# Rotary turn of q and k: ScalarE copies the tiles out of PSUM, VectorE turns them by one product of 528 columns and a sum

## The chip, the cores and the metric

The kernel runs on one core of one Trainium2 chip. The time is device microseconds of one launch. Its engines work side by side, each through its own list of instructions, and wait for each other by semaphores: TensorE (PE, with its weight loads as PEld), VectorE (DVE), ScalarE (ACT), GpSimd (POOL) and SyncE (SP), which here only starts DMAs. Matmul results land in PSUM, in eight banks; everything else lies in SBUF, 128 partitions wide.

## The reference

One step of a decoder of two layers on 256 prompt tokens and 8 sample tokens (264 columns). Each layer adds three gated branches (a state-space branch, a retention branch, a convolution branch) and a feed-forward part, dense in the first layer and of 8 experts in the second. The change touches the retention branch's queries and keys, four heads of 128 channels each:

```python
def rotary(x, pos):
    half = RET_DK // 2
    freqs = ROPE_BASE ** (-jnp.arange(half, dtype=jnp.float32) / half)
    ang = pos[:, None] * freqs[None, :]
    cos = jnp.cos(ang)[None, :, None, :]
    sin = jnp.sin(ang)[None, :, None, :]
    x1 = x[..., :half]
    x2 = x[..., half:]
    return jnp.concatenate([x1 * cos - x2 * sin, x2 * cos + x1 * sin], axis=-1)
...
    qh = rotary(q.astype(f32).reshape(bsz, seq_len, RET_HEADS, RET_DK), pos)
    kh = rotary(k.astype(f32).reshape(bsz, seq_len, RET_HEADS, RET_DK), pos) * (RET_DK ** -0.5)
```

Each head's 128 channels are turned in pairs: the first 64 rows of a tile need the other 64 rows, and the other way round.

## The kernel before

Activations stand with channels on the partitions and the 264 tokens as columns. Every weight matrix is streamed in blocks of 128 x 128, eight to a chunk of 128 x 1024, through a ring of five slots. Products are made exact by parts: ScalarE rounds a chunk to its high part (`high_weights`, L1140), VectorE subtracts it to get the low part (`low_weights`, L1509), and TensorE makes three matmuls for each block (L673 to L675). A tile of the combined input projection takes one chunk, 24 matmuls.

The lists of all engines are written out by hand. In each layer TensorE's order is: four tiles cb, ca and zs, four q, four k, eight v (L758), then transposes of v and of the turned k (L767, L774), the scores, outputs and states of the four heads (L785 to L804), and then the gates and the other branches. Tile results rotate over seven PSUM banks; `full(key)` waits until TensorE has filled a tile, `freed(key)` is the semaphore that says that it has been read out, `evicted_by_act(key)` and `evicted_by_dve(key)` wait for that. Each of these helpers first issues the splits of the weight chunks up to two ahead of the tile it names. So the splits lie among the other work of ScalarE and VectorE, in a fixed order, and TensorE waits for the low part of a chunk (`low_done`) before it uses it.

VectorE turns the q and k tiles at L1693 to L1711. For each it has three products straight out of PSUM (L1706): the whole tile by the cosines, and either half of the rows, read from one half of the partitions and written to the other, by the sines; then a wait for its own last product (`link`) and the sum into `qT` or `kT` (L1532 through the helper `add`), which frees the bank. The keys' factor is the scalar of the products. `rope` holds both tables, [128, 2, 264]; `tmp` [128, 2, 264] holds the two products. Before this stretch stand convolution steps of the conv branch (`conv_ops`, L1635 and L1640), four in each zs tile; behind it, in the eight v tiles, VectorE runs the split and two (layer 0) or three (layer 1) more steps a tile, then the k-decay product (L1722) on the transposed keys, which TensorE waits for ahead of the scores.

ScalarE copies out the tiles cb, zs and v; between zs and v it has only the weight splits and one DMA issue. `gate` [128, 2, 264] is its buffer for the sigmoid gates later in the layer. GpSimd builds the state-space matrices of the layer meanwhile, in groups of eight products (`sliced`, L2125), ends with `gb_ready` (L2195), starts state loads, and makes a small product `dd` into `gate` (L2203, in the trace under its helper's line L2110) ahead of its wait for the four states (L2206); behind this wait it loads two more states, makes the turns (`first_turns`, `more_turns`), and stores the kernel (L2229). In layer 0 it is busy with this through the q, k and v tiles; in layer 1 the groups were made earlier, during the dense feed-forward part.

SyncE issues the loads, among them that of the decay table into the place of `rope` (L600), after the last k tile is turned.

Of the kernel before, what the change touches and what calls it, by code (L numbers as in the profile page):

```python
# [23 lines left out]
P = 128  # L24
# [4 lines left out]
T = SEQ + NS  # L29
# [6 lines left out]
HEADS = 4  # L36
# [193 lines left out]
def build(nc, a):  # L230
# [8 lines left out]
    ACT = mybir.ActivationFunctionType  # L239
    ALU = mybir.AluOpType  # L240
# [6 lines left out]
    with ExitStack() as ctx:  # L247
# [11 lines left out]
        def sem(name):  # L259
            return ctx.enter_context(nc.semaphore(name))  # L260
# [11 lines left out]
        gate = sb("gate", [P, 2, T])  # L272
        tmp = sb("tmp", [P, 2, T])
# [16 lines left out]
        rope = table[:, 0:2 * T].rearrange("p (w t) -> p w t", w=2)  # L290
# [20 lines left out]
        qT = zone[:, 4248:5304].rearrange("p (h t) -> p h t", h=HEADS)  # L311
        kT = zone[:, 5304:6360].rearrange("p (h t) -> p h t", h=HEADS)
# [182 lines left out]
        s_out = [sem(f"s_out{b}") for b in range(4)]  # L495
        st_out = sem("st_out")
        qs_ready = sem("qs_ready")
        cn_ready = sem("cn_ready")
        masked_v = sem("masked_v")
        gelu_done = sem("gelu_done")  # L500
# [36 lines left out]
        def at(key):  # L537

            return bank[PLACE[key] % NBANK]

        def out_of(key):

            return evicted[PLACE[key] % NBANK], PLACE[key] // NBANK + 1

        def freed(key):
            return evicted[PLACE[key] % NBANK]
# [31 lines left out]
        def _(sp):  # L578
# [13 lines left out]
            for n in range(2, N_CHUNKS):  # L592
                if n >= RING:

                    sp.wait_ge(mm_done, CHUNK_DONE[n - RING])
                sp.dma_start(weights(n, ring), a["weights"][n]).then_inc(loaded[n % RING], 16)
                for l in range(DEPTH):
                    if n == CHUNK_OF[(l, "v", 3)] + RING:

                        sp.wait_ge(*out_of((l, "k", 3)))  # L600
                        sp.dma_start(decay, a["decay"]).then_inc(table_in, 16)
                for l in range(DEPTH):
                    step = n - RING - CHUNK_OF[(l, "k", 0)]
                    if step == 0:

                        sp.wait_ge(zscr_out, 16 * (l + 1))
                        sp.wait_ge(xin_zero, 1)
                    if 0 <= step < S // 2:
                        for i in (2 * step, 2 * step + 1):
                            sp.dma_start(xin[S - 1 - i:P:S, :, 0:NC], zg[:, :, i * NC:(i + 1) * NC]).then_inc(xin_in, 16)  # L610
                    if step == S // 2:
                        sp.dma_start(xin[S - 1:P:S, :, NC:NC + NS], zg[:, :, SEQ:T]).then_inc(xin_in, 16)
                        sp.dma_start(xin[0:P:S, :, NC + NS:NC + 2 * NS], zg[:, :, SEQ:T]).then_inc(xin_in, 16)
                if n == CHUNK_OF[(0, "gl", 0)] + RING:

                    sp.wait_ge(h_ready, 1)
                    sp.dma_start(rope, a["rope"]).then_inc(table_in, 16)
# [7 lines left out]
            l = DEPTH - 1  # L625
            sp.wait_ge(mm_done, DONE[(l, "xt", 5)])
            sp.dma_start(g_fin, a["gfin"]).then_inc(g_fin_in, 16)
            for i in range(3):
                lo, n = UT[i]
# [19 lines left out]
            for i in range(3):  # L649
                lo, n = UT[i]  # L650
                sp.dma_start(xfin[0:n, i, :], x_rows[lo:lo + n, :]).then_inc(x_back[i], 16)
            for i in range(3):
                lo, n = UT[i]
# [6 lines left out]
        def _(pe):  # L660
# [89 lines left out]
            for l in range(DEPTH):  # L750
# [11 lines left out]
                for i in range(4):  # L762
                    it, half = i // 2, i % 2
                    pe.wait_ge(*out_of((l, "v", 4 * half + 3)))
                    out = open_tile((l, "vt", i))
                    for m in range(4):
                        mm = pe.transpose(out[:, m * P:(m + 1) * P], vT[:, 4 * half + m, it * P:(it + 1) * P], ident[:, :])  # L767
                    mm.then_inc(mm_done, 1)
                pe.wait_ge(*out_of((l, "k", 3)))
                pe.wait_ge(qs_ready, l + 1)  # L770
                for i in range(2):
                    out = open_tile((l, "kt", i))
# [17 lines left out]
                for h in range(HEADS):  # L790
                    if h + 1 < HEADS:
                        scores(h + 1)
                    out = open_tile((l, "ou", h))
# [8 lines left out]
                    out = open_tile((l, "st", h))  # L802
# [5 lines left out]
                for half in range(2):  # L808
                    out = open_tile((l, "vs", half))
# [3 lines left out]
                out = open_tile((l, "ks", 0))  # L813
# [7 lines left out]
                for i in range(8):  # L821
                    out = open_tile((l, "win", i))
# [20 lines left out]
                for i in range(4):  # L843
                    out = open_tile((l, "si", i))
# [150 lines left out]
            l = DEPTH - 1  # L995
# [133 lines left out]
        def _(act):  # L1129
# [52 lines left out]
            for l in range(DEPTH):  # L1182
# [19 lines left out]
                for m in range(4):  # L1202
                    evicted_by_dve((l, "zs", m))
                act.dma_start(zscr.rearrange("(m p) t -> p m t", p=P), sigb[:, :, :]).then_inc(zscr_out, 16)
                for m in range(KD):
                    copy_out((l, "v", m), vT[:, m, :], at((l, "v", m))[:, 0:T])

# [285 lines left out]
        def _(dve):  # L1493
            order = [0]

            def link(ins):

                order[0] += 1
                ins.then_inc(dve_order, 1)
                dve.wait_ge(dve_order, order[0])  # L1500
# [12 lines left out]
            def full(key):  # L1513

                low_weights(CHUNK_OF[key] + 2)
                dve.wait_ge(mm_done, DONE[key])

            def evicted_by_act(key):
                low_weights(CHUNK_OF[key] + 2)
                dve.wait_ge(*out_of(key))  # L1520
# [10 lines left out]
            def add(out, x, y):  # L1531
                return dve.tensor_tensor(out, x, y, ALU.add)  # L1532
# [140 lines left out]
            for l in range(DEPTH):  # L1673
# [16 lines left out]
                    conv_ops(l, "zs")  # L1690
                dve.wait_ge(table_in, 16 * (2 * l + 1))

                for n in range(8):  # L1693
                    name, h = ("q", n) if n < 4 else ("k", n - 4)
                    to = qT if n < 4 else kT
                    w = 0 if n < 4 else 2
                    key = (l, name, h)
                    full(key)
                    if n > 0:
                        prev = (l, "q", n - 1) if n <= 4 else (l, "k", n - 5)  # L1700
                        evicted_by_act(prev)

                    s = 1.0 if n < 4 else P ** -0.5

                    def turned(out, x, y):
                        return dve.scalar_tensor_tensor(out=out, in0=x, scalar=s, in1=y, op0=ALU.mult, op1=ALU.mult)  # L1706

                    turned(tmp[:, 0, :], at(key)[:, 0:T], rope[:, 0, :])
                    turned(tmp[0:64, 1, :], at(key)[64:P, 0:T], rope[64:P, 1, :])
                    link(turned(tmp[64:P, 1, :], at(key)[0:64, 0:T], rope[0:64, 1, :]))  # L1710
                    add(to[:, h, :], tmp[:, 0, :], tmp[:, 1, :]).then_inc(freed(key), 1)  # L1711
                dve.wait_ge(*out_of((l, "q", 3)))
                dve.tensor_copy(qm[:, :, 0:NS * NS:NS + 1], qT[:, :, SEQ:T]).then_inc(qs_ready, 1)
                for m in range(8):
                    low_weights(CHUNK_OF[(l, "v", m)] + 2)
# [384 lines left out]
        def _(pool):  # L2100
            order = [0]

            def link(ins):

                order[0] += 1
                ins.then_inc(pool_order, 1)
                pool.wait_ge(pool_order, order[0])

            def mul(out, x, y):
                return pool.tensor_tensor(out, x, y, ALU.mult)  # L2110
# [33 lines left out]
            for l in range(DEPTH):  # L2144
# [54 lines left out]
                if l > 0:  # L2199
                    pool.wait_ge(mm_done, DONE[(l - 1, "dn", 7)])  # L2200
                pool.dma_start(xs_rows[:, 0:(TAPS - 1) * 4 * NS], a["convst"][l]).then_inc(conv_state_in, 16)
                few = [GP, G, GP]
                mul(dd, ident[0:GP, 0:GP].unsqueeze(1).broadcast_to(few), dskip[:, l, :].unsqueeze(2).broadcast_to(few)  # L2203
                    ).then_inc(dd_ready, 1)
                for h in range(HEADS):
                    pool.wait_ge(*out_of((l, "st", h)))  # L2206
                for b in range(2, 4):
                    pool.dma_start(states[b], a["sret"][l, b]).then_inc(s_in[b], 16)
                def first_turns():
# [216 lines left out]
```

## Time and profile before

| what | us |
|---|---|
| median of 3 runs | 1939.75 (1938.56 to 1941.22) |
| the profiled execution | 1934.72 |
| its span, first to last instruction | 1932.9 |
| PE busy | 1840.0 (95%) |
| DVE busy | 1542.4 (80%) |
| ACT busy | 1194.6 (62%) |
| POOL busy | 346.4 (18%) |
| PE's share of the chain that ended last | 54% |

The page's busy times are sums over stages of very different kinds: the expert loops of layer 1 take the second half of the span, with the DMA engines busy nine tenths and more, while the two layers' mixers, in which the change lies, have GpSimd busy in some slices and idle in others. A share of the whole says little about one stretch, so the rows below are taken from the stretches of the q, k and v tiles: about 74 to 131 us in layer 0 and 625 to 670 us in layer 1.

### The profile page before, as it was taken

How to read it: one execution, taken by the hardware profiler on the slowest of the kernel's cores; microseconds unless marked ns; L12 is line 12 of the kernel's file. 1: busy time of each engine (PE TensorE's matmuls, PEld its weight loads, DVE VectorE, ACT ScalarE, POOL GpSimd, SP SyncE). 2: the span in 40 equal slices, each digit the busy share in tenths (PEclk: the TensorE clock that was granted, in tenths of full speed). 3: DMA queues.
4: the chain of work that ended last, by engine and by line, in shares of the span. 5: the costliest groups of instructions: out<-in, count | busy, mean ns of one | idle time of the engine just before them, and what ended most of it. 6: DMA issues, size and time to landing. Idle time of an engine off the chain costs nothing.

```text
span 1932.9 us, 31436 instructions
## 1 busy us (share of the span) xinstructions
PE 1840.0 (95%) x11751; PEld 1552.6 (80%) x11751; DVE 1542.4 (80%) x1758; ACT 1194.6 (62%) x1274; POOL 346.4 (18%) x441
## 2 busy tenths in 40 slices
PE   7789989899999999999999999999999999999995
PEld 6788989899999988898677777777777777777774
DVE  6988886656647868865788888888888988888886
ACT  4236646544444465554777777677686776767775
POOL 7974100079800041000000000000000000000000
PEclk8899999999999999999899999999999999999998
DMA  5447544455554656546699999999999999999996
GB/s 189 141 152 230 189 153 156 140 198 181 197 176 167 187 153 222 172 163 255 248 364 372 370 372 375 358 373 377 349 385 358 374 377 354 377 364 365 381 364 239
DMA packets 106562, 527.50 MB, mean 273 GB/s; under 512 B 21879, under 2 KB 23319, under 8 KB 62519
## 3 DMA queue, kind: packets, MB, share of 16 engines
q1 hardware_dynamic: 96727, 489.80, 68.5%
q0 software_dynamic: 8688, 35.35, 6.3%
q8 instruction: 63, 1.03, 0.2%
q10 hardware_dynamic: 1056, 1.08, 0.2%
q14 instruction: 28, 0.23, 0.0%
HBM read 505.69 MB, written 20.50 MB: 272 GB/s over the span
## 4 chain that ended last, share of the span: by engine, by line
PE 54%; DVE 5%; issue 3%; ACT 2%; DMA 0%; DVEq 0%; POOL 0%; ACTq 0%; POOLq 0%
PE bank L673 17%; PE bank L675 17%; PE bank L674 17%; DVE s5m_parts L2040 2%; PE bank L1081 1%; ACT zone_parts L1442 1%; DVE ring_parts L1509 1%; DVE s5m L1529 1%; PE bank L1026 0%; PE bank L706 0%; PE bank L1113 0%; DMA x_rows<-work 0%; DVE zone L1640 0%; PE bank L904 0%; PE bank L900 0%
## 5 line engine op out<-in xcount | busy, mean ns | idle before, releaser
L2040 DVE TENSOR_TENSOR s5m_parts<-s5m,ring_parts 128x2048 fp32r<-128x2048 f32 x228 | 519.0, 2286 | 73.2 <-ACT ring_parts L1442 72.0
L1442 ACT ACTIVATE ring_parts<-s5m 128x2048 fp32r<-128x2048 f32 x228 | 432.0, 1917 | 83.3 <-DMA s5m<-in_experts 83.1
L1509 DVE TENSOR_TENSOR ring_parts<-ring,ring_parts 128x1024 fp32r<-128x1024 f32 x238 | 310.6, 1312 | 170.3 <-ACT ring_parts L1140 169.1
L673 PE MATMUL bank<-uT_parts,ring_parts 128*128 128x264 f32 x1312 | 384.4, 293 | 43.8 <-DVE ring_parts L1509 27.6
L674 PE MATMUL bank<-uT_hi,ring_parts 128*128 128x264 f32 x1312 | 378.1, 288 | 0.0
L675 PE MATMUL bank<-uT_hi,ring_parts 128*128 128x264 f32 x1312 | 377.3, 288 | 0.0
L1140 ACT ACTIVATE ring_parts<-ring 128x1024 fp32r<-128x1024 f32 x238 | 250.9, 1056 | 188.1 <-PE bank L675 152.4
L673 PE MATMUL bank<-s5m_parts,work_parts 128*112 128x512 f32 x896 | 359.3, 401 | 2.0 <-DVE table_parts L2032 2.0
L2040 DVE TENSOR_TENSOR s5m_parts<-s5m,zone_parts 128x2048 fp32r<-128x2048 f32 x112 | 255.4, 2286 | 52.4 <-ACT zone_parts L1442 52.4
L673 PEld LDWEIGHTS bank<-uT_parts,ring_parts 128*128 128x128 f32 x1312 | 252.9, 193 | 51.5 <-issue 50.1
L675 PE MATMUL bank<-ring_parts,work_parts 128*112 128x512 f32 x640 | 254.3, 397 | 0.0
L674 PEld LDWEIGHTS bank<-uT_hi,ring_parts 128*128 128x128 f32 x1312 | 253.6, 193 | 0.2
L674 PE MATMUL bank<-ring_parts,table_parts 128*112 128x512 f32 x640 | 253.4, 396 | 0.0
L675 PEld LDWEIGHTS bank<-uT_hi,ring_parts 128*128 128x128 f32 x1312 | 252.3, 192 | 0.0
L1442 ACT ACTIVATE zone_parts<-s5m 128x2048 fp32r<-128x2048 f32 x112 | 212.9, 1915 | 30.2 <-DMA s5m<-in_experts 29.4
L673 PEld LDWEIGHTS bank<-s5m_parts,work_parts 128*112 128x112 f32 x896 | 156.7, 175 | 51.3 <-issue 2.1
L673 PE MATMUL bank<-s5m_parts,zone_parts 128*112 128x512 f32 x448 | 177.1, 395 | 0.0
L673 PE MATMUL bank<-zone_parts,ring_parts 128*128 128x264 f32 x496 | 144.4, 291 | 2.7 <-DVE ring_parts L1509 2.1
L674 PEld LDWEIGHTS bank<-ring_parts,table_parts 128*112 128x112 f32 x640 | 113.1, 177 | 36.1
L675 PEld LDWEIGHTS bank<-ring_parts,work_parts 128*112 128x112 f32 x640 | 112.2, 175 | 37.2
L2284 POOL TENSOR_TENSOR work<-work 128x1 f32<-128x1 f32 x8 | 16.0, 2001 | 549.9 <-ACT work L1479 275.5
L1466 ACT ACTIVATE s5m<-bank 112x512 f32<-112x512 f32 x56 | 33.5, 598 | 127.9 <-PE bank L675 127.8
(351 smaller groups left out, 3101.2 us busy)
## 6 DMA issues: line engine op xcount, KB each, us to landing
s5m<-in_experts SPq DMA_DIRECT2D x340, 1024.0 KB, 6.5
ring<-in_weights SPq DMA_DIRECT2D x238, 512.0 KB, 3.3
work<-in_sret POOLq DMA_DIRECT2D x8, 512.0 KB, 5.4
zone<-in_sret POOLq DMA_DIRECT2D x8, 512.0 KB, 4.5
out_ret_s<-work POOLq DMA_DIRECT2D x8, 512.0 KB, 4.7
s5m<-kscr POOLq DMA_DIRECT2D x2, 2048.0 KB, 13.8
out_ret_s<-zone POOLq DMA_DIRECT2D x8, 512.0 KB, 6.6
xT<-in_xT SPq DMA_DIRECT2D x1, 1056.0 KB, 5.1
```

The lines of the kernel that those rows point to most:

```text
L673: pe.matmul(out, left[0], right[1], start=first, stop=False)
L674: pe.matmul(out, left[1], right[0], start=False, stop=False)
L675: return pe.matmul(out, left[0], right[0], start=False, stop=last)
L1081: mm = pe.transpose(bank[b][:, x * CAP:(x + 1) * CAP], hm[0:CAP, t % 2, x * P:(x + 1) * P], ident[0:CAP, 0:CAP])
L1140: act.activation(weights_hi(c), weights(c, ring), ACT.Copy).then_inc(high_done, 1)
L1442: act.activation(high_slot(c), slot(c, s5m), ACT.Copy).then_inc(high_done, 1)
L1466: act.activation(hm[0:CAP, t % 2, :], bank[t % 2][0:CAP, :], ACT.Silu).then_inc(evicted[t % 2], 1)
L1509: dve.tensor_tensor(weights(c, ring_parts), weights(c, ring), f32(weights_hi(c)), ALU.subtract).then_inc(low_done, 1)
L1529: return dve.tensor_tensor(out, x, y, ALU.mult)
L2040: dve.tensor_tensor(slot(c, s5m_parts), slot(c, s5m), f32(high_slot(c)), ALU.subtract).then_inc(low_done, 1)
L2284: pool.tensor_tensor(turn[:, 0:1], turn[:, 1:2], turn[:, 2:3], ALU.add).then_inc(pool_turn, 1)
```

## The change

ScalarE gets, between its zs and v tiles, three copies for each q and k tile: either half of the rows to the other half's place in the second part of a buffer, and the whole tile to the first part, with the keys' factor as the scale; the last copy frees the bank. The buffers are `tmp` and `gate` in turn, and a copy waits until the tile two before it has been turned (new semaphore `rope_done`). VectorE multiplies the buffer's 528 columns in place by both tables, and sums the two parts. The sine table's sign is exchanged on the host. Since `gate` is now in use until the last k tile is turned, GpSimd's product `dd` moves behind the wait for the states. Those who waited for the bank of the last k tile (SyncE's decay load, TensorE's transposes) wait for `rope_done`.

```diff
@@ SyncE
-                        sp.wait_ge(*out_of((l, "k", 3)))
+                        sp.wait_ge(rope_done, 2 * HEADS * (l + 1))
                         sp.dma_start(decay, a["decay"]).then_inc(table_in, 16)
@@ TensorE
-                pe.wait_ge(*out_of((l, "k", 3)))
+                pe.wait_ge(rope_done, 2 * HEADS * (l + 1))
                 pe.wait_ge(qs_ready, l + 1)
@@ ScalarE
                 act.dma_start(zscr.rearrange("(m p) t -> p m t", p=P), sigb[:, :, :]).then_inc(zscr_out, 16)
+                for n in range(2 * HEADS):
+                    key = (l, "q", n) if n < HEADS else (l, "k", n - HEADS)
+                    scale = 1.0 if n < HEADS else P ** -0.5
+                    full(key)
+                    if n >= 2:
+                        act.wait_ge(rope_done, 2 * HEADS * l + n - 1)
+                    to = (tmp, gate)[n % 2]
+                    act.activation(to[0:64, 1, :], at(key)[64:P, 0:T], ACT.Copy, scale=scale)
+                    act.activation(to[64:P, 1, :], at(key)[0:64, 0:T], ACT.Copy, scale=scale)
+                    act.activation(to[:, 0, :], at(key)[:, 0:T], ACT.Copy, scale=scale).then_inc(freed(key), 1)
                 for m in range(KD):
                     copy_out((l, "v", m), vT[:, m, :], at((l, "v", m))[:, 0:T])
@@ VectorE
-                for n in range(8):
-                    name, h = ("q", n) if n < 4 else ("k", n - 4)
-                    to = qT if n < 4 else kT
-                    w = 0 if n < 4 else 2
-                    key = (l, name, h)
-                    full(key)
-                    if n > 0:
-                        prev = (l, "q", n - 1) if n <= 4 else (l, "k", n - 5)
-                        evicted_by_act(prev)
-
-                    s = 1.0 if n < 4 else P ** -0.5
-
-                    def turned(out, x, y):
-                        return dve.scalar_tensor_tensor(out=out, in0=x, scalar=s, in1=y, op0=ALU.mult, op1=ALU.mult)
-
-                    turned(tmp[:, 0, :], at(key)[:, 0:T], rope[:, 0, :])
-                    turned(tmp[0:64, 1, :], at(key)[64:P, 0:T], rope[64:P, 1, :])
-                    link(turned(tmp[64:P, 1, :], at(key)[0:64, 0:T], rope[0:64, 1, :]))
-                    add(to[:, h, :], tmp[:, 0, :], tmp[:, 1, :]).then_inc(freed(key), 1)
-                dve.wait_ge(*out_of((l, "q", 3)))
+                for n in range(2 * HEADS):
+                    key = (l, "q", n) if n < HEADS else (l, "k", n - HEADS)
+                    to = qT if n < HEADS else kT
+                    x = (tmp, gate)[n % 2]
+                    evicted_by_act(key)
+                    link(mul(x[:, :, :], x[:, :, :], rope))
+                    add(to[:, n % HEADS, :], x[:, 0, :], x[:, 1, :]).then_inc(rope_done, 1)
+                dve.wait_ge(rope_done, 2 * HEADS * (l + 1))
                 dve.tensor_copy(qm[:, :, 0:NS * NS:NS + 1], qT[:, :, SEQ:T]).then_inc(qs_ready, 1)
@@ GpSimd
+                for h in range(HEADS):
+                    pool.wait_ge(*out_of((l, "st", h)))
                 few = [GP, G, GP]
                 mul(dd, ident[0:GP, 0:GP].unsqueeze(1).broadcast_to(few), dskip[:, l, :].unsqueeze(2).broadcast_to(few)
                     ).then_inc(dd_ready, 1)
-                for h in range(HEADS):
-                    pool.wait_ge(*out_of((l, "st", h)))
@@ host
-    sin = np.concatenate([np.sin(ang), -np.sin(ang)])
+    sin = np.concatenate([-np.sin(ang), np.sin(ang)])
```

## Rows read from the trace of the kernel before

**Rows 1.** Stretch: length, busy PE, PEld, DVE, ACT, POOL; granted clock, DMA.

```profile
104.00:131.00 27.00, 23.26 (x181) 21.69 (x180) 26.77 (x28) 10.59 (x17) 26.69 (x27) 1.00 0.48 160
625.00:647.00 22.00, 22.00 (x185) 22.00 (x184) 21.50 (x41) 8.03 (x8) 0.00 (x0) 1.00 0.73 224
```

**Rows 2.** Waits, 74 to 131 us: who for whom, us in total, times, longest.

```profile
PE bank L673 <- DVE ring_parts L1509: 10.6, 12, 5.8
...
PE bank L785 <- DVE s5m L1722: 1.2, 1, 1.2
```

**Rows 3.** Timeline, layer 1, VectorE: start, us, operation, shape, [idle before].

```profile
626.58 1.22 DVE L1509 TENSOR_TENSOR ring_parts<-ring,ring_parts 128x1024 fp32r<-128x1024 f32 x1
627.72 1.31 DVE L1706 SCALAR_TENSOR_TENSOR tmp<-bank,table 128x264 f32<-128x264 f32 x3
629.06 0.43 DVE L1532 TENSOR_TENSOR zone<-tmp 128x264 f32<-128x264 f32 x1
629.41 1.22 DVE L1509 TENSOR_TENSOR ring_parts<-ring,ring_parts 128x1024 fp32r<-128x1024 f32 x1
...
651.92 1.23 DVE L1509 TENSOR_TENSOR ring_parts<-ring,ring_parts 128x1024 fp32r<-128x1024 f32 x1 [0.48 <-ACT ring_parts L1140]
```

**Rows 4.** Timeline, layer 0, VectorE, turned tiles.

```profile
78.49 1.73 DVE L1509 TENSOR_TENSOR ring_parts<-ring,ring_parts 128x1024 fp32r<-128x1024 f32 x1
...
81.49 0.91 DVE L1532 TENSOR_TENSOR zone<-tmp 128x264 f32<-128x264 f32 x1
82.32 1.73 DVE L1509 TENSOR_TENSOR ring_parts<-ring,ring_parts 128x1024 fp32r<-128x1024 f32 x1
...
89.55 1.83 DVE L1509 TENSOR_TENSOR ring_parts<-ring,ring_parts 128x1024 fp32r<-128x1024 f32 x1
...
93.01 1.83 DVE L1509 TENSOR_TENSOR ring_parts<-ring,ring_parts 128x1024 fp32r<-128x1024 f32 x1
```

**Rows 5.** Timeline, layer 0, GpSimd: its groups of products.

```profile
75.27 3.86 POOL L2125 TENSOR_TENSOR s5m<-work 128x288 f32<-128x288 f32 x4
...
86.89 9.38 POOL L2125 TENSOR_TENSOR s5m<-s5m,work 128x288 f32<-128x288 f32 x8
...
104.02 9.19 POOL L2125 TENSOR_TENSOR work<-work 128x288 f32<-128x288 f32 x8
```

**Rows 6.** Timeline, layer 0, VectorE, v tiles and the k-decay product.

```profile
107.58 1.73 DVE L1509 TENSOR_TENSOR ring_parts<-ring,ring_parts 128x1024 fp32r<-128x1024 f32 x1
...
110.93 1.72 DVE L1509 TENSOR_TENSOR ring_parts<-ring,ring_parts 128x1024 fp32r<-128x1024 f32 x1
...
114.38 1.82 DVE L1509 TENSOR_TENSOR ring_parts<-ring,ring_parts 128x1024 fp32r<-128x1024 f32 x1
...
118.01 1.82 DVE L1509 TENSOR_TENSOR ring_parts<-ring,ring_parts 128x1024 fp32r<-128x1024 f32 x1
...
124.51 1.44 DVE L1509 TENSOR_TENSOR ring_parts<-ring,ring_parts 128x1024 fp32r<-128x1024 f32 x1
...
129.49 1.27 DVE L1722 TENSOR_TENSOR s5m<-bank,kdec 128x512 f32<-128x512 f32 x2
```

**Rows 7.** Timeline, layer 1, ScalarE: the copy of a v tile.

```profile
647.65 0.39 ACT L1158 ACTIVATE zone<-bank 128x264 f32<-128x264 f32 x1 [1.77 <-PE bank L675]
```

**Rows 8.** Timelines, layer 0: GpSimd's moved product and kernel store, VectorE's first turns.

```profile
132.55 1.04 POOL L2110 TENSOR_TENSOR gate<-ident,dskip 16x512 f32<-16x512 f32 x1
...
164.12 0.55 POOL L2229 DMA_DIRECT2D kscr<-s5m  x1
...
167.08 2.42 DVE L1529 TENSOR_TENSOR s5m<-work,table 128x1024 f32<-128x1024 f32 x3
```

**Rows 9.** Stretches as in group 1: pauses of TensorE, and what followed.

```profile
60.00:62.00 2.00, 0.00 (x0) 0.03 (x1) 2.00 (x3) 1.39 (x3) 2.00 (x3) 1.00 0.46 135
63.30:66.30 3.00, 3.00 (x16) 2.86 (x14) 2.93 (x5) 0.00 (x0) 2.92 (x6) 0.52 0.39 137
...
274.00:278.50 4.50, 1.72 (x15) 1.71 (x15) 4.47 (x8) 1.06 (x1) 0.00 (x0) 1.00 0.37 120
```

More of the change, by code:

```diff
@@ L497, in build @@
         qs_ready = sem("qs_ready")
+        rope_done = sem("rope_done")
         cn_ready = sem("cn_ready")
```

## Prediction

> **What bounds the kernel now.** The change touches one stretch, eight q and k tiles in each of the two layers, so I read the stretches and not the page's shares. First the table of busy time by stretch: in layer 1 the q and k tiles run from about 625 to 647 us, and TensorE is busy 22.00 of 22.00 us there while VectorE has 21.50; in layer 0 the v tiles that follow the q and k tiles (104 to 131 us) have TensorE at 23.26 of 27.00 and VectorE at 26.77 [rows 1]. So the same code is bound by TensorE in layer 1 and by VectorE in layer 0. Then the waits of layer 0 from 74 to 131 us: TensorE waited 12 times, 10.6 us, for VectorE's subtraction that makes the low weights (L1509), 5.8 us of it once, ahead of the first of these tiles, and 1.2 us for the k-decay product (L1722) ahead of the scores [rows 2]. For layer 1's tiles the same question gives no wait of TensorE on VectorE.
>
> Why layer 0 is slower shows in two timelines. In layer 1 one tile is a subtraction of 1024 columns (1.22 us), three products out of PSUM (1.31) and a sum of 264 columns (0.43); it repeats every 2.83 us (626.58 to 629.41) [rows 3]. In layer 0 the three products take the same 1.31 us, but the subtraction takes 1.73 and the sum 0.91, and the tile 3.83 (78.49 to 82.32); later it takes 3.46 (89.55 to 93.01) [rows 4]. The difference is what GpSimd does: in layer 0 it works through groups of eight two-input products on SBUF at this time, in layer 1 nothing [rows 1, 5]. So the rows are read best as a queue: an instruction of VectorE with two SBUF inputs waits for GpSimd's running one, and GpSimd for VectorE's; products with one input in PSUM do not wait, and under them GpSimd gets on for free [rows 3 to 5]. This is the point of the whole prediction, since the change replaces PSUM inputs by SBUF inputs.
>
> **The change part by part.** *Layer 1, VectorE.* Three products and a sum become one product of 528 columns and a sum. From 1.22 us at 1024 columns and 0.43 at 264 [rows 3] a column costs (1.22 - 0.43)/760 = 1.04 ns, so 528 columns take 0.43 + 264 x 1.04 ns = 0.70. VectorE saves about 0.61 us a tile, 4.9 us for eight. TensorE's time hides all of it: it had no idle time there [rows 1]. Gain 0.
>
> *Layer 1, ScalarE.* Added are 24 copies out of PSUM, three a tile; two of them exchange halves of 64 rows, a form that no row of before shows; the nearest, the copy of a whole v tile, takes 0.39 [rows 7], so three take at most 1.2 us. ScalarE is busy 8.03 of 22 us in the stretch [rows 1], with 8 x 1.2 more 17.6: covered. The copies stand ahead of the next tile's high weights in ScalarE's order, and VectorE's product now starts after them, so the last k tile is turned up to 0.6 us later (1.2 + 0.70 + 0.43 against 1.31 + 0.43). VectorE then waits 0.48 us in every v tile from 651.92 on [rows 3], so this is given back. Cost 0. If the cover were gone, it would be 0.6 us.
>
> *Layer 0, the eight tiles.* After the change every VectorE instruction of a tile has two SBUF inputs: subtraction, product, sum. The v tiles of layer 0 already run such a pattern, subtraction and two convolution steps of 256 columns: 3.35 us a tile (107.58 to 110.93) beside GpSimd's short form, 3.63 (114.38 to 118.01) beside its longer form, 2.49 beside its one-input form (124.51 to 129.49, two tiles) [rows 6]. A turned tile has 528 + 264 columns in place of 256 + 256, 280 more, 0.29 us: so 3.64 and 3.92 us. Before it was 3.83 and 3.46. GpSimd does one instruction between each two of VectorE's, three a tile, where it did three to four. Its queue from here: 4 short left (75.27), 8 short, 8 long (86.89), 16 short, 8 long, then 8 one-input ones [rows 5]. New: 12 short are 4 tiles, 8 long 2.67, 4 short 1.33: 4 x 3.64 + 2.67 x 3.92 + 1.33 x 3.64 = 29.9 us. Before: 5 x 3.83 + 3 x 3.46 = 29.5. Cost 0.4: VectorE's 4.9 us are eaten by eight more queue places and by products that no longer give GpSimd free time.
>
> *Layer 0, the v tiles behind.* GpSimd comes out of the stretch with 24 of its instructions done in place of the 28 that it had behind it at 104.02 [rows 5]. With 20 short and long ones left, not 16, the eight v tiles cost 4 x 3.35 + 2.67 x 3.63 + 1.33 x 2.49 = 26.4; the same sum for before is 2.67 x 3.35 + 2.67 x 3.63 + 2.67 x 2.49 = 25.3. The trace bears the sum out: its last seven tiles, 107.58 to 129.49, are 21.9 us [rows 6], as 25.3 - 3.35. Cost 1.1, together 1.5 us. By the mixture of tiles it could be 0.5 less or 1 more. All of it reaches the end: the k-decay product at 129.49 is what the scores already wait for [rows 2], and scores, state and copies follow in one chain.
>
> The Trainium skill has a rule on each side. Its page "SBUF — State Buffer", section "Who interferes with whom", says that a VectorE instruction with two SBUF inputs contends with a GpSimd instruction that reads SBUF, that one holds the pair for its whole length, and that one SBUF input alone does not contend; the trace agrees (0.91 against 0.43 for the same sum). Its page "VectorE: DVE Perf Modes", section "Rules for kernel authors", tells to reduce the count of VectorE instructions; by that alone halving it would give the first rival's time below, and the trace bears that out only where GpSimd is idle.
>
> *The rest.* GpSimd's product for the skip term moves behind its wait for the states, with the two state loads, the turns and the kernel store queued behind it. It takes 1.04 us at 132.55 [rows 8]. GpSimd issues the kernel store at 164.12, and VectorE first needs the turns at 167.08 [rows 8]: covered by about 3 us, cost 0; were it not, 1.0 in each layer. The SyncE load of the decay table and TensorE's transposes wait on a new semaphore that counts the same last sum as before: 0. PSUM banks come free earlier, and nothing waits for them. Bound from below for all of it: TensorE can win back no more than its waits after the first, 10.6 - 5.8 = 4.8 us [rows 2].
>
> **The rivals.** *Faster: the queue does not bind.* If product and sum of the new form slip in between GpSimd's instructions without waiting, VectorE's tile falls under TensorE's, and the waits go: -4.8 us, 1935.0. For it: the tiles of 3.46 us, which are too short for two such waits in each [rows 4]. Against it: the v tiles, with two-input instructions alone, pay for all three [rows 6]. It decides at a tile time of 2.83 us, with which TensorE never waits in layer 1 [rows 1, 3].
>
> *Slower: the clock falls in the longer wait.* TensorE's pause ahead of the scores grows from 1.2 [rows 2] to about 2.7 us. After a pause of 2 us (60 to 62) the stretch 63.3 to 66.3 had a granted clock of 0.52, near the lower level of 1.2 GHz; it lost 3.0 x 0.48 = 1.4 us. In 274 to 278.5, with 2.8 us idle, it stayed at 1.00 [rows 9]. If it falls for the scores, where TensorE's own chain is the limit, another 1.4 to 2.4 us are lost (2.4 if it lasts 5 us), so 1.5 + 2.0 = 3.5 us, 1943.2. It decides as soon as the granted clock of the scores' stretch is not the upper level (2.4 GHz).
>
> *ScalarE in the way.* If its three copies with the wait for the buffer two tiles back hold up the high weights, TensorE waits in layer 1: half a microsecond for each of eight tiles, 4 us on top, 1945.2. It needs copies of over 3 us a tile; 0.39 each speaks against it. *The moved product on the path* gives 1.5 + 1.0 = 2.5, 1942.2, in one layer.
>
> **How the numbers follow.** The profiled execution took 1934.72 us, with 1.8 around its span, and lies 5.0 below the median of 1939.75; the sum is a difference and is put on the median. Forecast 0.66: 1941.2 (1936.2 on the profiled one's scale). Clock 0.17: 1943.2. Faster 0.08: 1935.0. Moved product 0.06: 1942.2. ScalarE 0.03: 1945.2. Range 1937.5 to 1945.0: it reaches up past the clock's upper end (1.5 + 1 + 2.4 = 4.9, 1944.7) and down past a change that costs nothing; 1935.0 stays outside. A measurement of this kernel tells 0.2% (3.9 us) from no change: faster is the first rival and a little of the forecast's spread, 0.09; slower half of the clock rival, the ScalarE one and the forecast's upper tail, 0.19; same 0.72.
>
> **What would show it.** In layer 0: sums and products of the turned tiles at 0.8 us and more, well above the lengths in layer 1 (0.70 and 0.43); tile time 3.6 to 3.9; GpSimd's one-input group starting 5 to 6 us later than before; the k-decay product near 131.0. In layer 1: TensorE still without a pause, VectorE with idle time in each tile. I am wrong if the layer 0 tile falls to 3.0, if TensorE shows waits for VectorE in layer 1, or if a granted clock below 1.00 stands in the scores of layer 0.

## The result, and the profile after

The changed kernel takes 1943.44 us, median of 13 runs (1936.18 to 1944.94), beside 1940.85 of the kernel before on the same chip, also 13 runs (1938.46 to 1942.21). The ratio is 1.0015, 95% interval 1.0008 to 1.0022: slower by 2.9 us, between 1.6 and 4.3. The prediction said +1.5, in a range that holds the result; by its size the loss lies nearer to the 3.5 of the clock rival, and how much of it goes with the clock is taken up below.

The profiled execution took 1944.22 us (span 1942.4), 9.5 us more than that of before. Most of this doesn't belong to the change, as a second profile of each kernel will show; so places are compared first and totals last.

Busy time by stretch of after, as [rows 1] (columns: the stretch, its length, busy us and instructions of TensorE, its weight loads, VectorE, ScalarE and GpSimd; granted clock; share and rate of the DMAs):

```profile
104.00:131.00 27.00, 22.89 (x178) 21.33 (x177) 26.97 (x26) 10.60 (x17) 26.75 (x24) 1.00 0.49 159
625.00:647.00 22.00, 22.00 (x184) 22.00 (x183) 17.31 (x24) 14.41 (x28) 0.00 (x0) 1.00 0.68 218
```

In layer 1 VectorE's busy time fell from 21.50 to 17.31 us and ScalarE's rose from 8.03 to 14.41, and TensorE is busy 22.00 of 22.00 us as it was: the change does there what it says, and it buys nothing. In layer 0 VectorE and GpSimd are still busy throughout and TensorE is not.

VectorE's timeline in layer 0 (start, us, operation, shape), where [rows 4] and [rows 6] stood, two turned tiles first, then v tiles and the k-decay product:

```profile
77.68 1.72 DVE L1520 TENSOR_TENSOR ring_parts<-ring,ring_parts 128x1024 fp32r<-128x1024 f32 x1
79.33 1.22 DVE L1540 TENSOR_TENSOR gate<-gate,table 128x528 f32<-128x528 f32 x1
80.58 0.82 DVE L1543 TENSOR_TENSOR zone<-gate 128x264 f32<-128x264 f32 x1
81.32 1.73 DVE L1520 TENSOR_TENSOR ring_parts<-ring,ring_parts 128x1024 fp32r<-128x1024 f32 x1
...
92.23 1.84 DVE L1520 TENSOR_TENSOR ring_parts<-ring,ring_parts 128x1024 fp32r<-128x1024 f32 x1
...
96.17 1.83 DVE L1520 TENSOR_TENSOR ring_parts<-ring,ring_parts 128x1024 fp32r<-128x1024 f32 x1
...
107.38 1.73 DVE L1520 TENSOR_TENSOR ring_parts<-ring,ring_parts 128x1024 fp32r<-128x1024 f32 x1
...
110.73 1.72 DVE L1520 TENSOR_TENSOR ring_parts<-ring,ring_parts 128x1024 fp32r<-128x1024 f32 x1
...
131.24 1.28 DVE L1721 TENSOR_TENSOR s5m<-bank,kdec 128x512 f32<-128x512 f32 x2
```

A turned tile takes 3.64 us (77.68 to 81.32) beside GpSimd's short form and 3.94 (92.23 to 96.17) beside its long one. The product of 528 columns takes 1.22 us and the sum 0.82, where layer 1 has 0.71 and 0.43:

```profile
631.67 1.22 DVE L1520 TENSOR_TENSOR ring_parts<-ring,ring_parts 128x1024 fp32r<-128x1024 f32 x1
633.48 0.71 DVE L1540 TENSOR_TENSOR gate<-gate,table 128x528 f32<-128x528 f32 x1 [0.59 <-ACT gate L1215]
634.22 0.43 DVE L1543 TENSOR_TENSOR zone<-gate 128x264 f32<-128x264 f32 x1
```

There VectorE waits some 0.6 us in each tile for ScalarE's copies (0.39 us each), which wait for TensorE: the slack that it gained. GpSimd's timeline in layer 0, as [rows 5]:

```profile
102.68 8.69 POOL L2124 TENSOR_TENSOR s5m<-work 128x288 f32<-128x288 f32 x8
...
130.57 3.41 POOL L2190 TENSOR_SCALAR s5m<-s5m 128x288 f32<-128x288 f32 x8
...
146.45 1.05 POOL L2109 TENSOR_TENSOR gate<-ident,dskip 16x512 f32<-16x512 f32 x1 [9.24 <-ACT zone L1159]
```

Its one-input group starts at 130.57 us instead of 122.48; the product for the skip term stands at 146.45, with 9.24 us of waiting ahead of it that nobody waits for. Where TensorE pays is the wait ahead of the scores (waits from 74 to 134 us, as [rows 2], then TensorE's timeline):

```profile
PE bank L674 <- DVE ring_parts L1520: 10.8, 12, 5.9
...
PE bank L786 <- DVE s5m L1721: 3.8, 1, 3.8
```

```profile
132.57 0.70 PE L786 MATMUL bank<-zone 128*128 128x256 f32 x2 [3.83 <-DVE s5m L1721]
...
137.86 0.59 PE L786 MATMUL bank<-zone 128*128 128x256 f32 x2
```

The waits for low weights are as long as before (10.8 us, 10.6 before); the one for the k-decay product is 3.8 instead of 1.2. From the first head's scores to the second's are 5.29 us (132.57 to 137.86), 4.41 in the profile of before.

### The profile page after: what moved, and what is told of

The parts are those of the page before. It is cut to its first block, busy times and chain, and to the rows that moved or that the text cites. A ratio compares the mean times of both kernels' runs of the same rounds, so it can differ in the third digit from the quotient of the medians.

```text
span 1942.4 us, 31450 instructions
## 1 busy us (share of the span) xinstructions
PE 1846.4 (95%) x11751; PEld 1557.7 (80%) x11751; DVE 1542.5 (79%) x1726; ACT 1212.7 (62%) x1322; POOL 349.1 (18%) x441
## 4 chain that ended last, share of the span: by engine, by line
PE 53%; DVE 5%; issue 3%; ACT 3%; DMA 0%; DVEq 0%; ACTq 0%; POOL 0%; POOLq 0%
PE bank L674 17%; PE bank L676 16%; PE bank L675 16%; DVE s5m_parts L2039 2%; PE bank L1082 1%; ACT zone_parts L1453 1%; DVE ring_parts L1520 1%; PE bank L1027 1%; DVE s5m L1540 1%; PE bank L707 0%; PE bank L1114 0%; DMA x_rows<-work 0%; DVE zone L1651 0%; PE bank L905 0%; PE bank L901 0%
## 5 line engine op out<-in xcount | busy, mean ns | idle before, releaser
L674 PE MATMUL bank<-uT_parts,ring_parts 128*128 128x264 f32 x1312 | 386.2, 294 | 44.7 <-DVE ring_parts L1520 27.4
```

The costliest lines, as they stand in the source:

```text
L674: pe.matmul(out, left[0], right[1], start=first, stop=False)
```

## The experiments

Theory: VectorE's instructions with two SBUF inputs take turns with GpSimd's in layer 0, so that the shorter form is no faster there and GpSimd comes out later; layer 1 is TensorE's. First rival: the copies through ScalarE, or the order of the stages, cost what was lost. Second rival: the clock falls in the longer pause ahead of the scores.

**GpSimd's products taken away.** In `before_free` and `after_free` GpSimd works on one of eight slices in layer 0; the other seven are left out, their place is filled with zeros, and the state-space branch of that layer comes out different.

```diff
-                for j in range(0, GJ, 2):
+                for j in range(GJ - 2 if few_slices[0] else 0, GJ, 2):
...
+                if l == 0:
+                    link(pool.memset(s5m[:, 0:4096], 0.0))
...
```

> The kernel before, with seven of eight slices of GpSimd's state-space products in layer 0 left out (so the state-space branch of layer 0 is computed from zeros there). Queue theory (VectorE's instructions with two SBUF inputs and GpSimd's products take turns): the turned tiles of layer 0 go from 3.83 and 3.46 us to TensorE's pace of 2.9, the subtraction from 1.73 to 1.22, the sum from 0.91 to 0.43; the q, k and v tiles end 8 to 9 us sooner, the tiles before them some 8 more: about 1922 to 1926 us. ScalarE theory (what the change costs is its copies and the order of ScalarE's work): this run tells nothing of it, it is the base for the next one.

> The changed kernel with the same seven of eight slices left out. Queue theory: without GpSimd's products beside it the new form costs nothing and gains nothing, since TensorE sets the pace of 2.9 us a tile: the same time as the kernel before with the same slices left out, within 1 us; product 0.70, sum 0.43 in both layers. ScalarE theory: the loss stays, 2 to 3 us more than that kernel.

Measured: 1928.16 us, ratio 0.9942 (0.9928 to 0.9955), and 1924.53, ratio 0.9924 (0.9911 to 0.9938). The first lies above the 1922 to 1926 us that I expected. VectorE's timelines in layer 0: a line of before with GpSimd at work, then the old form and the new without it:

```profile
80.14 1.31 DVE L1706 SCALAR_TENSOR_TENSOR tmp<-bank,table 128x264 f32<-128x264 f32 x3
```

```profile
73.80 1.22 DVE L1509 TENSOR_TENSOR ring_parts<-ring,ring_parts 128x1024 fp32r<-128x1024 f32 x1
74.93 1.31 DVE L1706 SCALAR_TENSOR_TENSOR tmp<-bank,table 128x264 f32<-128x264 f32 x3
76.28 0.43 DVE L1532 TENSOR_TENSOR zone<-tmp 128x264 f32<-128x264 f32 x1
```

```profile
74.32 0.71 DVE L1540 TENSOR_TENSOR gate<-gate,table 128x528 f32<-128x528 f32 x1 [0.59 <-ACT gate L1215]
75.06 0.43 DVE L1543 TENSOR_TENSOR zone<-gate 128x264 f32<-128x264 f32 x1
75.41 1.22 DVE L1520 TENSOR_TENSOR ring_parts<-ring,ring_parts 128x1024 fp32r<-128x1024 f32 x1
```

Without GpSimd the subtraction goes from 1.72 to 1.22 us, the sum from 0.82 to 0.43 and the new product from 1.22 to 0.71, while the three products out of PSUM stay at 1.31. That is the queue, and the pair says which instructions stand in it. The Trainium skill's page "SBUF — State Buffer", section "Who interferes with whom", has this rule, and the pair agrees with it in each length. The loss is gone too: the new form is not slower there. The medians are 3.6 us apart, where I had expected no more than 1. In the two traces 0.7 us of that stands at TensorE's short pause behind layer 0's scores (143.31 and 142.64 us). The runs' mean granted clock differs as well (0.9762 and 0.9790, means of five runs each); by the price of the clock worked out below, about 2.5 us go with it.

**One layer at a time.** `only_l0` has the new form in layer 0 alone, `only_l1` in layer 1 alone.

```diff
+        NEW_FORM = (0,)
...
+                if l in NEW_FORM:
```

> The new form in layer 0 alone, the old form in layer 1 (each layer loads the sine table that fits it). Queue theory: all of the loss is here, 1.5 to 3 us over before (1942.5 to 1944), with tiles of 3.64 and 3.93 us. ScalarE theory: half of the loss at most, about 1 us, since the copies are the same in both layers.

> The new form in layer 1 alone, the old form in layer 0. Queue theory: GpSimd is idle in layer 1's tiles and TensorE has no pause there, so no difference from before, within 0.7 us either way. ScalarE theory: about 1 us or more slower. A theory that VectorE's saved 4.9 us are worth something in layer 1 expects 1 us or more faster.

Measured: layer 0 alone 1942.77 us, ratio 1.0013 (1.0004 to 1.0022); layer 1 alone 1940.60, ratio 1.0005 (0.9996 to 1.0014). The loss is layer 0's, and layer 1 is worth nothing that can be measured. The first rival falls with it: ScalarE makes the same copies in layer 1, and `only_l1` has GpSimd's product moved in both layers without a loss. Nor do the copies hold up layer 0: between 74 and 131 us of after the list of waits has none of VectorE for any engine, and TensorE's matmuls wait for VectorE alone.

**TensorE kept busy.** `after_busy` fills the pause ahead of the scores with 28 transposes that nobody reads.

```diff
+                if l == 0:
+                    busy = open_tile((l, "sc", 0))
+                    for x in range(28):
+                        pe.transpose(busy[:, 0:P], vT[:, x % 8, 0:P], ident[:, :])
                 pe.wait_ge(*out_of((l, "kt", 1)))
```

> The changed kernel, with 28 more transposes of v blocks in layer 0 into the bank that the first scores overwrite, ahead of TensorE's wait for the k-decay product (28 x 0.11 = 3.1 us of work in a pause of 3.8 us). Clock theory (TensorE's longer pause makes the granted clock fall in the scores): granted 1.00 from 130 to 150 us, the first to the second head's scores back from 5.3 to 4.4 us, 0.9 to 1.7 us less than the changed kernel. Rival (the fall comes of other things than this pause, and its place is chance): the granted clock there is 0.91 as before and the time the same within 0.5 us.

Measured: 1940.80 us, ratio 1.0010 (1.0001 to 1.0019). TensorE's timeline, then the stretch of the scores in after and in this kernel (columns as above):

```profile
128.22 3.22 PE L780 MATMUL bank<-ident,zone 128*128 128x128 f32 x28
132.22 0.70 PE L790 MATMUL bank<-zone 128*128 128x256 f32 x2 [0.79 <-DVE s5m L1725]
...
136.26 0.59 PE L790 MATMUL bank<-zone 128*128 128x256 f32 x2
```

```profile
130.00:150.00 20.00, 17.43 (x101) 15.70 (x102) 11.05 (x27) 7.44 (x14) 10.32 (x21) 0.91 0.29 94
```

```profile
130.00:150.00 20.00, 18.99 (x129) 17.22 (x127) 12.25 (x30) 8.23 (x15) 11.23 (x26) 1.00 0.35 129
```

The granted clock of the stretch is 1.00 instead of 0.91, and head to head it is 4.04 us instead of 5.29. I took this for the proof that the second rival had come true. The last three runs show that it is no proof: one profile of each kernel is not enough here. By the ratios, 1.0010 and 1.0015, the two kernels are not told apart.

**VectorE's work moved out of the way.** `after_rx` and `before_rx` take one convolution step from each v tile and put the eight of layer 0 behind its score products.

```diff
-CONV_AT = {"zs": (2, 4), "v": (2, 3), "pre": (0, 4), ...
+CONV_AT = {"rx": (8, 0), "zs": (2, 4), "v": (1, 3), "pre": (0, 4), ...
...
+                conv_ops(l, "rx")
```

> The changed kernel, with one convolution step instead of two in each v tile of layer 0 and the other eight behind the scores, where VectorE stands idle for 4 us. Queue theory: a v tile has two instructions in the queue with GpSimd in place of three, 2.5 us by the sum, so TensorE's 2.9 set the pace, the k-decay product starts at about 126 to 127 us instead of 131.2, and the kernel takes 4 to 5 us less than the changed one, 1938.5 to 1939.5. Rival (GpSimd's late end is what holds): the k-decay product is no earlier than 130, gain under 1.5 us.

> The kernel before, with the same eight convolution steps moved. Queue theory: the k-decay product at 126 to 127 us instead of 129.5, 2.5 to 3.5 us less than before (1936 to 1937). Against the same move in the changed kernel it tells whether the change still costs when the v tiles are no longer bound by VectorE: the queue theory expects a difference of 0 to 1 us there, in place of 2.6.

Measured: 1935.31 us, ratio 0.9981 (0.9971 to 0.9990), and 1934.52, ratio 0.9969 (0.9957 to 0.9981). VectorE in layer 0 of `before_rx`:

```profile
107.17 1.72 DVE L1509 TENSOR_TENSOR ring_parts<-ring,ring_parts 128x1024 fp32r<-128x1024 f32 x1
108.81 0.92 DVE L1640 SCALAR_TENSOR_TENSOR zone<-zone,vecs 128x256 f32<-128x256 f32 x1
109.66 1.73 DVE L1509 TENSOR_TENSOR ring_parts<-ring,ring_parts 128x1024 fp32r<-128x1024 f32 x1
...
126.67 1.29 DVE L1722 TENSOR_TENSOR s5m<-bank,kdec 128x512 f32<-128x512 f32 x2 [1.17 <-PE bank L774]
```

A v tile takes 2.49 us (107.17 to 109.66) where it took 3.35 to 3.63, and the k-decay product, at 126.67, now waits for TensorE. One instruction fewer in each of these tiles is worth more than the change moves in either direction, and more than I expected (6.0 us for the old form, where I had 2.5 to 3.5). The run doesn't part the queue from the work itself: of the 0.86 us that a tile loses, a step alone takes 0.48 where GpSimd is idle (in `only_l1_fill`, below). Of the change's loss 0.8 us is left in the traces: from the first subtraction to the k-decay product are 51.96 us in the new form (75.08 to 127.04) and 51.19 in the old (75.48 to 126.67). The times don't tell it so closely: 0.8 us by the medians, 2.3 by the ratios, whose intervals overlap.

**The slack of layer 1 used.** `only_l1_fill` is `only_l1` with one convolution step beside each turned tile; `best` has this in layer 1, and in layer 0 the old form with the move of `before_rx`.

```diff
+                        add(to[:, n % HEADS, :], x[:, 0, :], x[:, 1, :]).then_inc(rope_done, 1)
+                        conv_ops(l, "qk")
```

> Old form in layer 0, new form in layer 1, and one convolution step behind each turned tile of layer 1 (eight steps that then are missing at the end of the series, beside the retention projection, where VectorE's steps stand in the chain). If VectorE's saved time can be used: TensorE still without a pause in the turned tiles, eight steps of 0.42 us fewer ahead of the convolution's mean, 1 to 3 us less than before (1937 to 1939). Rival (the chain there is ScalarE's or TensorE's): no difference within 0.7 us.

> What seemed worth keeping, put together: layer 0 turns its tiles in the old form and takes its last eight conv steps behind the score products (as in before_rx); layer 1 turns them in the new form with one conv step beside each turned tile, and ends its conv steps behind its scores too. If the two gains add, before_rx's -6.3 us in medians and the -0.5 to -2 us of only_l1_fill against the kernel before give a ratio of 0.9955 to 0.997 (1930 to 1934 us where before has 1940). If layer 1's DVE idle time is worth nothing because TensorE paces those tiles throughout, the ratio is before_rx's own, 0.9969, within its interval of 0.9957 to 0.9981.

Measured: 1938.70 us, ratio 0.9995 (0.9986 to 1.0004), and 1930.89, ratio 0.9959 (0.9944 to 0.9975). VectorE in layer 1 of `only_l1_fill`:

```profile
629.37 0.48 DVE L1657 SCALAR_TENSOR_TENSOR zone<-zone,vecs 128x256 f32<-128x256 f32 x1
...
824.16 1.23 DVE L1526 TENSOR_TENSOR ring_parts<-ring,ring_parts 128x1024 fp32r<-128x1024 f32 x1 [1.96 <-ACT ring_parts L1146]
```

The step of 0.48 us fits into the slack, and 200 us later VectorE has 1.96 us idle, at a place where `only_l1` has none: time that the change frees can be spent, but by this alone it isn't measurable. `best` has the lowest time of all, 8 us below the kernel before. How much of that is layer 1's stays open, as its interval overlaps that of `before_rx`.

**The lateness without the form, and both kernels once more.** `before_late` is the kernel before with five products that nobody reads ahead of layer 0's k-decay product. `after_again` and `before_again` are the two kernels unchanged, for a second profile.

```diff
+                if l == 0:
+                    for x in range(5):
+                        link(mul(tmp[:, 1, :], tmp[:, 0, :], tmp[:, 0, :]))
```

> The kernel before, with five products of 264 columns (tmp by tmp, 0.43 us each, into a buffer that nothing reads) in layer 0 between VectorE's last v tile and its k-decay product: the lateness of the new form without the form, about 2.1 us at the k-decay product. Theory (the new form costs what it delays this product, and what the clock takes for the longer pause ahead of the scores): the pause grows from 1.2 to about 3.3 us, the granted clock of 130 to 150 us falls below 1.00, and the ratio is that of the change in layer 0, 1.001 to 1.002 (1942 to 1944 us). Rival (the form costs something else as well, in the stages behind, where the traces of the new form show longer spells of the lower clock level around 203 and 278 us): this kernel keeps the short spell there (0.97 of 200 to 250 us, 1.00 of 250 to 300) and the ratio is 1.0005 to 1.001.

> The changed kernel once more, for a second profiled execution. If the longer spells of the lower clock level behind the scores belong to the new form, the stretch 200 to 250 us shows 0.93 again, and 720 to 760 us 0.87; if they belong to the execution, at least one of them differs. The layer 0 tiles, the k-decay product near 131 us and the fall at the scores (0.91 of 130 to 150 us) should stand in both.

> The kernel before once more, for a second profiled execution, since its first one lies 5 us under the median. Expected near 1939 to 1941 us: the k-decay product near 129.5 us again and 1.00 in 130 to 150 us, with more of the lower clock level somewhere behind than in the first one. If the first profile is what the kernel always does, the granted shares of the stretches are the same and the time is again about 1935.

Measured: 1946.14 us, ratio 1.0036 (1.0022 to 1.0049); the single executions took 1937.51 us (after) and 1941.03 (before). TensorE's first score product (timeline) and the stretch from 130 to 150 us (columns as above), of `before_late`, `after_again` and `before_again` in turn:

```profile
133.04 1.22 PE L785 MATMUL bank<-zone 128*128 128x256 f32 x2 [3.49 <-DVE s5m L1725]
```

```profile
130.00:150.00 20.00, 16.96 (x89) 15.03 (x90) 10.66 (x27) 6.04 (x12) 5.01 (x9) 0.83 0.24 81
```

```profile
131.96 0.70 PE L786 MATMUL bank<-zone 128*128 128x256 f32 x2 [3.81 <-DVE s5m L1721]
```

```profile
130.00:150.00 20.00, 17.82 (x117) 16.29 (x118) 12.27 (x30) 8.50 (x15) 11.23 (x26) 1.00 0.38 132
```

```profile
130.25 1.13 PE L785 MATMUL bank<-zone 128*128 128x256 f32 x2 [2.31 <-DVE s5m L1722]
```

```profile
130.00:150.00 20.00, 19.75 (x120) 17.83 (x121) 11.61 (x28) 8.81 (x16) 8.89 (x22) 0.91 0.41 148
```

A share of 0.91 in 20 us is a spell of some 3.6 us at the lower level (1.2 GHz), 1.00 is the upper level (2.4 GHz) throughout. The same changed kernel, with the same pause (3.83 and 3.81 us), had 0.91 once and 1.00 once; the kernel before had 1.00 after a pause of 1.17 and 0.91 after one of 2.31. The spells farther behind vary in the same way: from 200 to 250 us the changed kernel was granted 0.93 in its first profile and 1.00 in its second, here in this order.

```profile
200.00:250.00 50.00, 50.00 (x393) 46.05 (x392) 42.20 (x85) 27.78 (x54) 5.50 (x10) 0.93 0.62 200
```

```profile
200.00:250.00 50.00, 49.92 (x416) 45.52 (x415) 40.85 (x80) 30.13 (x58) 5.50 (x10) 1.00 0.69 220
```

So most of the 9.5 us between the first two profiles belongs to the executions. `before_late` came out above both expectations: 2.28 us of added products cost 7 us (4.3 to 9.5). Its trace accounts for about 4: the products and a spell of the lower level that lasted twice as long as in after. The rest is open, so this kernel is no measure of what lateness alone costs. It does refute the rival of that run: the new form costs no more than a like delay in the old code, rather less.

## Why the prediction was right, and where its sizes were off

Nine profiles show layer 0 in one form or the other. Taken from VectorE's timeline (the first tile's subtraction, the k-decay product) and TensorE's (the pause ahead of the scores):

| kernel | form in layer 0 | first subtraction | k-decay product | between | pause | clock, 130 to 150 us |
|---|---|---|---|---|---|---|
| before | old | 74.68 | 129.49 | 54.81 | 1.17 | 1.00 |
| only_l1 | old | 76.02 | 130.45 | 54.43 | 1.17 | 1.00 |
| before_again | old | 73.63 | 128.92 | 55.29 | 2.31 | 0.91 |
| only_l1_fill | old | 73.74 | 129.07 | 55.33 | 2.32 | 0.91 |
| only_l0 | new | 74.95 | 131.53 | 56.58 | 3.07 | 0.91 |
| after | new | 74.06 | 131.24 | 57.18 | 3.83 | 0.91 |
| after_again | new | 73.49 | 130.63 | 57.14 | 3.81 | 1.00 |
| after_busy | new | 73.74 | 130.89 | 57.15 | 0.79 (filled) | 1.00 |
| before_late | old, delayed | 74.55 | 131.69 | 57.14 | 3.49 | 0.83 |

Executions come in two kinds, whatever the form: in those that reach the first subtraction before 74.1 us, GpSimd's group of eight near 60 us took 7.12 us instead of 5.93 (GpSimd's timeline in before and in `before_again`). Why is open. Like kinds have to be compared.

```profile
59.52 5.93 POOL L2125 TENSOR_TENSOR work<-work 128x256 f32<-128x256 f32 x8
```

```profile
59.79 7.12 POOL L2125 TENSOR_TENSOR work<-work 128x256 f32<-128x256 f32 x8
```

The like pair of the early kind is `before_again` and `after_again`. For each, in this order, VectorE's timeline (the first subtraction, the copy behind the last turned tile, the k-decay product) and GpSimd's (the one-input group):

```profile
73.63 1.72 DVE L1509 TENSOR_TENSOR ring_parts<-ring,ring_parts 128x1024 fp32r<-128x1024 f32 x1
...
102.74 0.72 DVE L1713 COPY qm<-zone 128x32 f32<-128x32 f32 x1
...
128.92 1.28 DVE L1722 TENSOR_TENSOR s5m<-bank,kdec 128x512 f32<-128x512 f32 x2
```

```profile
124.41 5.67 POOL L2191 TENSOR_SCALAR s5m<-s5m 128x288 f32<-128x288 f32 x8
```

```profile
73.49 1.72 DVE L1520 TENSOR_TENSOR ring_parts<-ring,ring_parts 128x1024 fp32r<-128x1024 f32 x1
...
103.48 0.59 DVE L1712 COPY qm<-zone 128x32 f32<-128x32 f32 x1
...
130.63 1.27 DVE L1721 TENSOR_TENSOR s5m<-bank,kdec 128x512 f32<-128x512 f32 x2
```

```profile
129.96 3.41 POOL L2190 TENSOR_SCALAR s5m<-s5m 128x288 f32<-128x288 f32 x8
```

*Layer 1, gain 0 and cost 0: right.* Product and sum took 0.71 and 0.43 us (forecast 0.70 and 0.43), ScalarE's three copies 0.39 or less each, TensorE had no pause, and `only_l1` is not told from the kernel before.

*Layer 0, the eight tiles: +0.4 forecast, +0.5 to +0.9 measured.* The tile times, 3.64 and 3.94 us, are those of the forecast (3.64 and 3.92), and the eight took 29.99 us in `after_again` (73.49 to 103.48) where 29.9 had been worked out. What was off is the old side: it takes 29.48 in before, the one profile that I had, and 29.11 in `before_again` (73.63 to 102.74) and in `only_l1`, which are of different kinds.

*The v tiles behind: +1.1 forecast, +1.0 (early kind) to +1.3 measured.* From the end of the turned tiles to the k-decay product the old form takes 26.18 us in `before_again` and 25.33 in before, the new one 27.15 in `after_again` and 26.62 in `only_l0`. GpSimd's later end, forecast 5 to 6 us, is 5.6 in the like pair (129.96 against 124.41); the 8.1 of the first two profiles compares an early execution with a late one. Together the k-decay product comes 1.9 us later after the first subtraction (57.15 against 55.3; 56.58 against 54.4 to 54.8), where the sum had 1.5. Farther on, at TensorE's short pause near 157 us and with a spell of the lower clock level in both, the new form is 1.7 us later after the first subtraction (after, 84.90, against `before_again`, 83.13; TensorE's timelines, in this order):

```profile
158.96 3.94 PE L850 MATMUL bank<-s5m 128*64 128x48 f32 x128 [0.56 <-ACT s5m L1159]
```

```profile
156.76 3.94 PE L849 MATMUL bank<-s5m 128*64 128x48 f32 x128 [0.56 <-ACT s5m L1158]
```

*The pause ahead of the scores: right as a growth, wrong as a length.* The forecast added 1.5 us to a pause of 1.2. The like pair grew from 2.31 to 3.81, by 1.5; but 1.2 was the pause of one kind of execution only.

*The clock rival, given 0.17: neither the forecast's case nor refuted.* I wrote that I would be wrong if a granted clock below 1.00 stood in the scores of layer 0. It stood there in the first profile of after, and by that test the clock rival had come true. The second profile of after has 1.00 there, and the second one of before has 0.91. Over all profiles with the full work of layer 0 the clock was below 1.00 in that stretch in five of the six with a pause of 2.3 us or more, and in none of the others (1.2 us or less; the two with `rx` and `best` had 0.94). One such spell costs about 1 us: from the k-decay product to TensorE's short pause near 157 us are 26.5 to 26.9 us without it, 27.4 to 27.9 with it, and 28.8 with the double one of `before_late`. So the longer pause may well add to the odds.

What the clock is worth in the whole time can be read from the mean granted clock that stands on record with each run. In the 11 runs of `only_l0` and the 21 of before beside them, 0.001 less of it goes with some 0.9 us more (one slope for both kernels and a step between them). At the same clock `only_l0` is 2.0 us slower (1.3 to 2.7); its lower mean (0.9768 against 0.9775) makes the other 0.6. The same sum for `after_busy`, with its pause filled, gives 2.0 (1.5 to 2.5) as well, and there the clock is not lower (0.9784 against 0.9779). So some 2 us of the loss are the queue's, as the 1.9 of the traces says, and what is left of the measured 2.9 fits the clock. That the longer pause lowers the clock is still argued and not shown. The range held the result because it was drawn past the clock rival; the queue's own cost was put at 1.5 and came out at 1.7 to 2.0. The step that failed is the rule by which I meant to read one profile as the verdict.

*The other rivals.* "The queue does not bind" fell with the tile of 3.64 us, and the free pair shows what it would have taken. ScalarE is in nobody's way: `only_l1` shows no loss. The moved product costs nothing, as forecast (`only_l1`), with less cover left: GpSimd issues the kernel store at 167.43 us and VectorE begins the turns at 169.70, 2.3 us later, where 3 us were counted [rows 8].

The Trainium skill's rule for this change, fewer VectorE instructions (page "VectorE: DVE Perf Modes", section "Rules for kernel authors"), is borne out by VectorE's busy time where GpSimd is idle (21.50 to 17.31 us in layer 1) and by no time of the kernel: there TensorE sets the pace.

## What to carry to other kernels

Before inputs are moved from PSUM to SBUF to save VectorE instructions, look at what GpSimd does at that time. In this kernel the number of instructions with two SBUF inputs set the time of a tile, not the number of instructions. What paid here was to take such an instruction out of the contended stretch (one step for each v tile: 3.7 and 6.0 us under the kernel before, with part of it the step's own length), and not to turn a tile with fewer instructions. When two profiles differ by more than the medians do, profile each kernel a second time before the difference is explained.

## What the runs showed of the hardware

An unchanged kernel was granted different clocks at the same place in two executions (0.91 and 1.00 at the scores after pauses of 3.83 and 3.81 us; 0.93 and 1.00 from 200 to 250 us, where TensorE has no pause to speak of). Turns with GpSimd cost a VectorE instruction with two SBUF inputs 0.4 to 0.5 us at 128x288 beside the short form (1.22 to 1.72; 0.71 to 1.22; 0.43 to 0.82) and 0.5 to 0.6 beside the long one (1.22 to 1.84; 0.71 to 1.30; 0.43 to 0.92), with little regard to the instruction's own length; with one input in PSUM it cost nothing (1.31 us for three with GpSimd at work and without).
